# The first RMS norm of a two-layer decoder step: sums of squares by rows of x, and copies of x by two engines

## The chip, the core and the metric

The kernel runs on one core of a Trainium2 chip. TensorE (PE) multiplies, VectorE (DVE) and ScalarE (ACT) do the vector work, GpSimd (POOL) builds constants and issues some transfers, SyncE (SP) issues most transfers. The engines run side by side, each through its own instructions in their order, and meet at semaphores. The metric is the device time of one execution, in microseconds. Before the change it is 1342.11 us, the median of three runs (1341.56 to 1343.53).

## The reference, cut to what matters

One step of a two-layer decoder for a prompt of 256 tokens and 8 sequences of 8 sample tokens, 320 tokens of width 2048 in all, in fp32. Each layer norms its input, modulates it by values that come from the conditioning `c`, and runs a mixer (layer 0: window attention beside a gated recurrence; layer 1: a gated short convolution) between two large projections:

```python
def rms_norm(x, w):
    xf = x.astype(jnp.float32)
    y = xf * lax.rsqrt(jnp.mean(xf * xf, axis=-1, keepdims=True) + RMS_EPS)
    return (y * w.astype(jnp.float32)).astype(x.dtype)

cond = jax.nn.silu(c)
for layer in range(2):
    mod = cond @ ada_w[layer] + ada_b[layer]              # 2048 x 6144
    shift, scale, gate = jnp.split(mod, 3, axis=-1)
    h = rms_norm(x, norm_w[layer]) * (1 + scale) + shift
    x = x + gate * mixer(h)
```

## The kernel before, in words

Activations lie transposed: features on the 128 partitions, the 320 tokens along the row, so that x is 16 tiles of 128x320. Each weight matrix is streamed in quarters of 512 KB. ScalarE makes the high part of a quarter (`wh`, L1164), VectorE the rest (`wl`, L1595), and TensorE forms three products for each tile (L722 to L724: high by high, high by the activation's rest, rest by high). Activations are split in the same way into `hh` and `hl`; `low_part` (L1679) writes `hl` and releases the products.

The order on every engine is written out by hand, and the change is in the start, before the first projection product. There each engine goes through this:

- SyncE issues `c`, then x in its natural layout (`xnat`: tokens on partitions, 2048 columns, two tiles of 128 tokens and one of 64; L371, L372), then the first twelve of sixteen 512 KB loads of `ada_w`. The last four wait for the first four ada pieces of TensorE, and the first weight quarters stand behind them in the queue.
- TensorE transposes `c` (L740), two blocks of small vectors (L751, L752) and the convolution state (L755), and then x in eight pairs `j` of tiles: six transposes for each pair (L766), into the halves of the PSUM tensor `pproj` in turn. A pair waits until the pair two before it has been copied out (`xc_act`). From the fifth pair on an ada piece follows each pair (`ada_chunk`, `piece`, L629: the product of `cond` with 512 KB of `ada_w`). Then come four more pieces, the product of the norm (`norm_sum(0)`, L748: all ones by the sums of squares, which adds over the partitions and spreads the sum), eight more pieces and the selection (`ada_select(0)`, L733) that puts the first modulation values on the partitions.
- ScalarE evacuates the results of the small transposes (L1190, L1193, and `sct`, L1197), then squares each pair of x from PSUM into `xsq` (L1205) and copies the pair to its place in `acts` (L1206). Then it computes the roots by `Ln` and `Exp` (L1210, L1212, called by `token_rsqrt(0)`), copies the ada sums out (`ada_evac(0)`, L1177) and starts to split weights and to modulate.
- VectorE adds the squares tile by tile into `ssq` (L1641), scales the spread sums (L1654, in `token_norm`), improves the roots by one newton step (L1645 to L1649), multiplies two pairs of x by the roots (`first_normed`, L1683) and adds the biases to the modulation values (L1613, in `mod_first`). Then follow the modulation, `wl` and `hl`.

The second layer's norm uses the same helpers and is left as it is, but for its counts. Two lines carry the wait around which the order turns, TensorE's for a free bank:

```python
            if j >= 2:
                pe.wait_ge(xc_act, 2 * j - 2)
```

Of the kernel before, what the change touches and what calls it, by code (L numbers as in the profile page):

```python
# [29 lines left out]
ALU = mybir.AluOpType  # L30
ACT = mybir.ActivationFunctionType
# [3 lines left out]
P = 128  # L35
D = 2048
# [71 lines left out]
def hybrid_step_kernel(nc, a, o):  # L108
# [3 lines left out]
    def sem(name):  # L112
        return ctx.enter_context(nc.semaphore(name))
# [76 lines left out]
    m8 = cols(38, 1, WIN + NB * 72, NJ)  # L190
    xsq = soft[:, :].rearrange("p (a e t) -> p a e t", a=2, e=2)

# [51 lines left out]
    s_a1, s_a2 = [sem(f"ada_first1_landed{n}") for n in range(4)], [sem(f"ada_first2_landed{n}") for n in range(4)]  # L244
    s_xt = sem("x_transposed")
    s_ag = [sem(f"ada_gap_landed{n}") for n in range(2)]
    h_nrm, h_aff = sem("h_normed"), sem("h_affine")
    s_cst, s_vec, s_xin, s_cin, s_scin = (sem(x) for x in ("const_landed", "vec_landed", "x_landed", "c_landed", "sc_landed"))
    hi_ready, lo_ready, quarter_used = (sem(x) for x in ("hi_ready", "lo_ready", "quarter_used"))
# [11 lines left out]
    ss_done, ss_sum, ms_ready, rs_ready = sem("ss_done"), sem("ss_summed"), sem("ms_ready"), sem("rs_ready")  # L261
    sqr = sem("sq_ready")
    xc_act = sem("xt_written")
# [103 lines left out]
    def _(sp):  # L367
        sp.dma_start(cnat[0:1, 0, :], a["c_prompt"]).then_inc(s_cin, 16)
        sp.dma_start(cnat[1:NSEQ, 0, :], a["c_sample"]).then_inc(s_cin, 16)
        for t in range(2):  # L370
            sp.dma_start(xnat[:, t, :], a["x_prompt"][0, t * P:(t + 1) * P, :]).then_inc(s_xin, 16)  # L371
        sp.dma_start(xnat[0:NS, 2, :], a["x_sample"].rearrange("b j d -> (b j) d")).then_inc(s_xin, 16)  # L372
        def load_ada(G):
# [109 lines left out]
    def _(pool):  # L483
# [67 lines left out]
        pool.dma_start(ckn[:], a["cache_k"][0].rearrange("b s k d -> s b (k d)")).then_inc(k_in, 16)  # L551
        pool.wait_ge(xc_act, KC)
        pool.wait_ge(h_ready, KC)
# [68 lines left out]
    def _(pe):  # L622
# [120 lines left out]
        def norm_sum(layer):  # L743
            if layer == 0:
                pe.wait_ge(sqr, KC + 1)
            else:
                pe.wait_ge(ss_done, KC)
            mm(bank[2][:, 0:T], ones[:], ssq, start=True, stop=True).then_inc(ss_sum, 1)  # L748
# [7 lines left out]
        last.then_inc(s_tp, 1)  # L756
        pe.wait_ge(s_xin, 48)
        pe.wait_ge(cond_done, 1)
        for j in range(KC // 2):
            if j >= 2:  # L760
                pe.wait_ge(xc_act, 2 * j - 2)
            for e in range(2):
                c = 2 * j + e
                for t in range(3):
                    r = P if t < 2 else NS
                    last = tr(pproj[:, 2 * (j % 2) + e, t * P:t * P + r], xnat[0:r, t, c * P:c * P + P], ident[0:r, 0:r])  # L766
            last.then_inc(s_xt, 1)
            if j >= 4:
                ada_chunk(j - 4)
        ada_first(1)  # L770
        pe.wait_ge(consts, 2)
        norm_sum(0)
        for G in range(2, 4):
            ada_first(G)
        pe.wait_ge(vecs_done, 1)
        ada_select(0)
        pe.wait_ge(xc_act, KC)
        for n in range(2):
# [357 lines left out]
    def _(act):  # L1136
# [60 lines left out]
        A(sct[:], bank[3][:, 0:256].rearrange("p (c r) -> p c r", c=KC), ACT.Copy).then_inc(s_tpe, 3)  # L1197
        for j in range(KC // 2):
            act.wait_ge(s_xt, j + 1)
            ps = pproj[:, 2 * (j % 2):2 * (j % 2) + 2, 0:T]  # L1200
            if j == 0:
                act.wait_ge(cond_done, 1)
            if j >= 2:
                act.wait_ge(sqr, 2 * j - 1)
            A(xsq[:, j % 2], ps, ACT.Square).then_inc(h_sq, 2)  # L1205
            A(acts[:, C_X0 + 2 * j:C_X0 + 2 * j + 2, :], ps, ACT.Copy).then_inc(xc_act, 2)  # L1206

        def rsqrt(out, in_):

            st(A(out, in_, ACT.Ln))  # L1210
            st.settle()
            return A(out, out, ACT.Exp, scale=-0.5)  # L1212

        def token_rsqrt(layer):
# [236 lines left out]

        token_rsqrt(0)
        ada_evac(0)
# [116 lines left out]
    def _(dve):  # L1570
# [64 lines left out]
        tt(lb[:, 0, :], lbl, lbl, ALU.subtract).then_inc(lb_exp, 1)  # L1635
        V.memset(ssq, 0.0).then_inc(sqr, 1)
        for j in range(KC // 2):
            dve.wait_ge(h_sq, 2 * j + 2)
            for e in range(2):
                dve.wait_ge(sqr, 2 * j + e + 1)  # L1640
                tt(ssq, ssq, xsq[:, j % 2, e, :], ALU.add).then_inc(sqr, 1)  # L1641

# [8 lines left out]
        def token_norm(layer):  # L1651

            dve.wait_ge(ss_sum, layer + 1)
            tsc(hb[:, 0, :], bank[2][:, 0:T], 1.0 / D, EPS, ALU.mult, ALU.add).then_inc(ms_ready, 1)  # L1654
            dve.wait_ge(rs_ready, layer + 1)
            st(newton(rstd, hb[:, 0, :], hb[:, 1, :]))
            st.settle()
# [52 lines left out]
        st.settle()  # L1710
        token_norm(0)
        for j in range(2):
# [352 lines left out]
        def add_squares(u):  # L2065

            dve.wait_ge(h_sq, KC + u + 1)
            for m in range(2):
                tt(ssq, ssq, hb[:, m, :], ALU.add).then_inc(ss_done, 1)
                dve.wait_ge(ss_done, 2 * u + m + 1)  # L2070
# [170 lines left out]
```

## Time and profile before

| | |
|---|---|
| median of three runs | 1342.11 us |
| the profiled execution, device time | 1343.21 us |
| its span | 1341.6 us |
| TensorE busy | 1303.6 us, 97% of the span |
| VectorE busy | 740.4 us, 55% |
| ScalarE busy | 570.8 us, 43% |
| DMA | 281.80 MB, mean 210 GB/s |

The span runs from the first to the last instruction of the profiled execution; its device time lies around it. In the views, PE is the matmuls and PEld the weight loads that run beside them; L12 is line 12 of the kernel; `out<-in` names the tensors written and read; "idle before" is the time that the engine did nothing ahead of a row, with what ended it. Matmuls are pipelined and their ends are modelled, so the distance from one start to the next tells more than a duration. A transpose on TensorE is one matmul record here and a product of fp32 data is two.

### The profile page before, as it was taken

The page shows a single profiled execution, that of the slowest core. Times are in us where ns is not written, and L with a number is a line of the kernel's source. Part 1 is how long each engine was busy: PE and PEld are TensorE (multiplying, and loading weights), DVE is VectorE, ACT ScalarE, POOL GpSimd, SP SyncE. Part 2 cuts the span into 40 slices and gives each one's busy share as a digit, 9 for nine tenths or more (in the row PEclk, how much of TensorE's full clock was granted, in tenths as well). Part 3 has the DMA queues.
Part 4 walks back from the last instruction along what each step waited for, and adds up shares of the span by engine and source line. Part 5 has one row for each costly group of instructions (what it writes and reads, how often), then busy time and mean ns, then how long its engine had stood idle before and what let it go on. Part 6 is the DMA issues. An engine that isn't in the chain of part 4 may idle for free.

```text
span 1341.6 us, 25476 instructions
## 1 busy us (share of the span) xinstructions
PE 1303.6 (97%) x10250; PEld 1205.1 (90%) x10250; DVE 740.4 (55%) x1460; ACT 570.8 (43%) x855; POOL 84.1 (6%) x161
## 2 busy tenths in 40 slices
PE   5899999999999999999999899999999999999996
PEld 3688898888898989899998799999999999999996
DVE  2445577655868777756444844444535454444441
ACT  3443355465646565654233633333332333333331
POOL 5000012000011111000000000000000000000101
PEclk9999999999999999999999999999999999999999
DMA  9999896565666666577795365564646445454550
GB/s 307 330 374 340 289 341 212 171 217 171 211 200 224 225 222 236 192 236 271 261 374 194 93 207 155 191 204 143 216 138 212 142 142 156 144 154 144 165 167 30
DMA packets 198644, 281.80 MB, mean 210 GB/s; under 512 B 9690, under 2 KB 161731, under 8 KB 197907
## 3 DMA queue, kind: packets, MB, share of 16 engines
q1 hardware_dynamic: 192514, 258.58, 58.6%
q0 software_dynamic: 5744, 21.51, 4.9%
q8 instruction: 77, 1.26, 0.4%
q10 hardware_dynamic: 282, 0.23, 0.1%
q14 instruction: 27, 0.22, 0.1%
HBM read 269.66 MB, written 12.47 MB: 210 GB/s over the span
## 4 chain that ended last, share of the span: by engine, by line
PE 93%; DVE 2%; DMA 2%; ACT 1%; issue 1%; ACTq 0%; POOL 0%; POOLq 0%; DVEq 0%
PE pproj L654 16%; PE pproj L655 16%; PE pproj L656 16%; PE pproj L672 8%; PE pproj L674 7%; PE pproj L673 7%; PE bank L629 7%; PE pproj L722 2%; PE pproj L724 2%; PE pproj L723 2%; PE pproj L766 1%; PE bank L931 1%; DMA raw<-in_even_w_in 1%; DMA acts<-in_state_conv 1%; PE bank L986 1%; PE bank L959 1%
## 5 line engine op out<-in xcount | busy, mean ns | idle before, releaser
L654 PE MATMUL pproj<-hh,wh 128*128 128x320 f32 x1216 | 378.2, 311 | 5.6 <-DVE hl L1679 5.6
L655 PE MATMUL pproj<-hl,wh 128*128 128x320 f32 x1216 | 376.3, 309 | 0.0
L656 PE MATMUL pproj<-hh,wl 128*128 128x320 f32 x1216 | 376.2, 309 | 0.0
L1578 DVE TENSOR_TENSOR wl<-raw,wh 128x1024 fp32r<-128x1024 f32 x180 | 219.7, 1225 | 277.2 <-ACT wh L1145 275.4
L1145 ACT ACTIVATE wh<-raw 128x1024 fp32r<-128x1024 f32 x180 | 190.3, 1059 | 345.3 <-PE pproj L656 340.1
L654 PEld LDWEIGHTS pproj<-hh,wh 128*128 128x128 f32 x1216 | 228.7, 188 | 11.2 <-issue 8.0
L655 PEld LDWEIGHTS pproj<-hl,wh 128*128 128x128 f32 x1216 | 228.8, 188 | 0.0
L656 PEld LDWEIGHTS pproj<-hh,wl 128*128 128x128 f32 x1216 | 228.7, 188 | 0.0
L1164 ACT ACTIVATE wh<-raw 128x1024 fp32r<-128x1024 f32 x116 | 122.3, 1056 | 197.4 <-PE pproj L674 134.3
L672 PE MATMUL pproj<-hh,wh 128*128 128x320 f32 x640 | 205.6, 321 | 0.0
L674 PE MATMUL pproj<-hh,wl 128*128 128x320 f32 x640 | 197.7, 309 | 0.0
L673 PE MATMUL pproj<-hl,wh 128*128 128x320 f32 x640 | 197.6, 309 | 0.0
L1595 DVE TENSOR_TENSOR wl<-raw,wh 128x1024 fp32r<-128x1024 f32 x116 | 141.6, 1221 | 51.8 <-ACT wh L1164 51.4
L672 PEld LDWEIGHTS pproj<-hh,wh 128*128 128x128 f32 x640 | 120.1, 188 | 19.2 <-issue 17.7
L673 PEld LDWEIGHTS pproj<-hl,wh 128*128 128x128 f32 x640 | 120.3, 188 | 0.5
L674 PEld LDWEIGHTS pproj<-hh,wl 128*128 128x128 f32 x640 | 120.2, 188 | 0.0
L722 PE MATMUL pproj<-hh,wh 128*128 128x320 f32 x256 | 82.6, 323 | 3.9 <-DVE hl L1679 3.9
L723 PE MATMUL pproj<-hl,wh 128*128 128x320 f32 x256 | 79.7, 311 | 0.0
L724 PE MATMUL pproj<-hh,wl 128*128 128x320 f32 x256 | 79.7, 311 | 0.0
L654 PE MATMUL pproj<-yh,wh 128*128 128x320 f32 x256 | 79.7, 311 | 0.0
L656 PE MATMUL pproj<-yh,wl 128*128 128x320 f32 x256 | 79.1, 309 | 0.0
L655 PE MATMUL pproj<-yl,wh 128*128 128x320 f32 x256 | 79.1, 309 | 0.0
(333 smaller groups left out, 1568.8 us busy)
## 6 DMA issues: line engine op xcount, KB each, us to landing
adaw<-in_ada_w SPq DMA_DIRECT2D x152, 512.0 KB, 6.9
raw<-in_odd_w_in SPq DMA_DIRECT2D x128, 512.0 KB, 3.9
raw<-in_even_w_in SPq DMA_DIRECT2D x104, 512.0 KB, 5.3
ada<-in_ada_w SPq DMA_DIRECT2D x32, 512.0 KB, 9.0
raw<-in_even_w_out SPq DMA_DIRECT2D x32, 512.0 KB, 5.8
raw<-in_odd_w_out SPq DMA_DIRECT2D x32, 512.0 KB, 3.6
s<-in_state_hgrn POOLq DMA_DIRECT2D x8, 512.0 KB, 5.4
out_sh_s<-s POOLq DMA_DIRECT2D x8, 512.0 KB, 4.4
```

The source lines that it names most:

```text
L654: mm(out, wh[:, q, k, cs], oph[:, kk, :], start=(kk == 0), stop=False)
L655: mm(out, wh[:, q, k, cs], opl[:, kk, :], start=False, stop=False)
L656: last = mm(out, wl[:, q, k, cs], oph[:, kk, :], start=False, stop=(kk == KC - 1))
L672: mm(out, wh[:, n % 4, k, cs], hh[:, kk, :], start=(kk == 0), stop=False)
L673: mm(out, wh[:, n % 4, k, cs], hl[:, kk, :], start=False, stop=False)
L674: last = mm(out, wl[:, n % 4, k, cs], hh[:, kk, :], start=False, stop=(kk == KC - 1))
L722: mm(out, wh[:, n % 4, k, cs], hh[:, kk, :], start=(k == 0), stop=False)
L723: mm(out, wh[:, n % 4, k, cs], hl[:, kk, :], start=False, stop=False)
L1145: A(wh[:, q], raw[:, q], ACT.Copy).then_inc(hi_ready, 1)
L1164: A(wh[:, n % 4], raw[:, n % 4], ACT.Copy).then_inc(hi_ready, 1)
L1578: tt(wl[:, q], raw[:, q], wh[:, q].bitcast(F32), ALU.subtract).then_inc(lo_ready, 1)
L1595: tt(wl[:, n % 4], raw[:, n % 4], wh[:, n % 4].bitcast(F32), ALU.subtract).then_inc(lo_ready, 1)
```

## The change

The sums of squares of the first norm are taken from `xnat`, with tokens on the partitions: ScalarE squares each of the three row tiles in one pass over its 2048 columns (into `xjunk`, which nothing reads) and accumulates the row sums into a column of `rows_ss`. The three passes stand where ScalarE's loop over pairs began, behind `sct`. VectorE scales the three columns, ScalarE takes `Ln` and `Exp` of them, VectorE does the newton step and multiplies the identity by each column (`diag`), and TensorE multiplies all ones by the three diagonals, which spreads the roots over the partitions along the row. This `spread` stands behind the transposes of x and the fourth ada piece; `norm_sum(0)` behind the eighth is gone. VectorE copies the spread roots to `rstd`.

The squares and adds by pairs are gone. The copies of x go to ScalarE for even pairs and to VectorE for odd pairs; TensorE's wait for a free bank names the engine that copies the pair two before. ScalarE's first copy waits for the three row sums and its root passes stand between its first and its second copy; VectorE's first copy follows the scaling, its next ones follow the diagonals. The waits for the landing of x have a semaphore for each row tile.

```diff
     vnat1 = cols(36, 1, P, 96)
     vnat2 = cols(37, 1, P, 91)
     m8 = cols(38, 1, WIN + NB * 72, NJ)
-    xsq = soft[:, :].rearrange("p (a e t) -> p a e t", a=2, e=2)
+    xjunk = cols(52, 1, D)
+    diag = soft[:, 0:3 * P].rearrange("p (t k) -> p t k", t=3)
+    rows_ss, rows_ms, rows_y, rows_t = (stmp[:, 4 * n:4 * n + 3] for n in range(4))
 
 
     def scratch(name, shape, off):
...
     s_aq = [sem(f"ada_landed{n}") for n in range(4)]
     s_a1, s_a2 = [sem(f"ada_first1_landed{n}") for n in range(4)], [sem(f"ada_first2_landed{n}") for n in range(4)]
     s_xt = sem("x_transposed")
+    s_xn = [sem(f"x_landed{n}") for n in range(3)]
+    xc_dve, row_sums, diag_done, spread = (sem(n) for n in ("xt_written_dve", "row_sums", "row_roots_diagonal", "row_roots_spread"))
     s_ag = [sem(f"ada_gap_landed{n}") for n in range(2)]
     h_nrm, h_aff = sem("h_normed"), sem("h_affine")
-    s_cst, s_vec, s_xin, s_cin, s_scin = (sem(x) for x in ("const_landed", "vec_landed", "x_landed", "c_landed", "sc_landed"))
+    s_cst, s_vec, s_cin, s_scin = (sem(x) for x in ("const_landed", "vec_landed", "c_landed", "sc_landed"))
     hi_ready, lo_ready, quarter_used = (sem(x) for x in ("hi_ready", "lo_ready", "quarter_used"))
     h_sq, xc_new, lb_exp = sem("squared"), sem("x1_written"), sem("lb_exp")
     hp_out = sem("prompt_state_stored")
...
     csig, cond_done = sem("csig"), sem("cond_done")
     stored, x1_loaded = sem("x_and_conv_state_stored"), sem("x_reloaded")
     ss_done, ss_sum, ms_ready, rs_ready = sem("ss_done"), sem("ss_summed"), sem("ms_ready"), sem("rs_ready")
-    sqr = sem("sq_ready")
     xc_act = sem("xt_written")
     z_sig, z_psum, z_done = sem("z_sigmoid"), sem("z_scaled"), sem("z_gated")
 
...
         sp.dma_start(cnat[0:1, 0, :], a["c_prompt"]).then_inc(s_cin, 16)
         sp.dma_start(cnat[1:NSEQ, 0, :], a["c_sample"]).then_inc(s_cin, 16)
         for t in range(2):
-            sp.dma_start(xnat[:, t, :], a["x_prompt"][0, t * P:(t + 1) * P, :]).then_inc(s_xin, 16)
-        sp.dma_start(xnat[0:NS, 2, :], a["x_sample"].rearrange("b j d -> (b j) d")).then_inc(s_xin, 16)
+            sp.dma_start(xnat[:, t, :], a["x_prompt"][0, t * P:(t + 1) * P, :]).then_inc(s_xn[t], 16)
+        sp.dma_start(xnat[0:NS, 2, :], a["x_sample"].rearrange("b j d -> (b j) d")).then_inc(s_xn[2], 16)
         def load_ada(G):
 
             for s in range(4):
...
 
         pool.wait_ge(quarter_used, 18)
         pool.dma_start(ckn[:], a["cache_k"][0].rearrange("b s k d -> s b (k d)")).then_inc(k_in, 16)
-        pool.wait_ge(xc_act, KC)
+        pool.wait_ge(xc_act, KC // 2)
+        pool.wait_ge(xc_dve, KC // 2)
         pool.wait_ge(h_ready, KC)
         pool.dma_start(xspill, acts[:, C_X0:C_X0 + KC, :].rearrange("p c t -> p (c t)")).then_inc(stored, 16)
 
...
         last.then_inc(s_tp, 1)
 
         def norm_sum(layer):
-            if layer == 0:
-                pe.wait_ge(sqr, KC + 1)
-            else:
-                pe.wait_ge(ss_done, KC)
+            pe.wait_ge(ss_done, KC)
             mm(bank[2][:, 0:T], ones[:], ssq, start=True, stop=True).then_inc(ss_sum, 1)
 
         pe.wait_ge(s_vec, 16 * 9)
...
         for c in range(KC):
             last = tr(bank[3][:, 16 * c:16 * c + 16], scnat[:, 0, c * P:c * P + P], ident[0:16, 0:16])
         last.then_inc(s_tp, 1)
-        pe.wait_ge(s_xin, 48)
+        for t in range(3):
+            pe.wait_ge(s_xn[t], 16)
         pe.wait_ge(cond_done, 1)
         for j in range(KC // 2):
             if j >= 2:
-                pe.wait_ge(xc_act, 2 * j - 2)
+                pe.wait_ge(xc_dve if j % 2 else xc_act, 2 * (j // 2))
             for e in range(2):
                 c = 2 * j + e
                 for t in range(3):
...
             last.then_inc(s_xt, 1)
             if j >= 4:
                 ada_chunk(j - 4)
-        ada_first(1)
-        pe.wait_ge(consts, 2)
-        norm_sum(0)
-        for G in range(2, 4):
+        pe.wait_ge(diag_done, 1)
+        for t in range(3):
+            r = P if t < 2 else NS
+            last = mm(bank[2][:, t * P:t * P + r], ones[0:r, :], diag[0:r, t, 0:r], start=True, stop=True)
+        last.then_inc(spread, 1)
+        for G in range(1, 4):
             ada_first(G)
         pe.wait_ge(vecs_done, 1)
         ada_select(0)
-        pe.wait_ge(xc_act, KC)
+        pe.wait_ge(xc_act, KC // 2)
+        pe.wait_ge(xc_dve, KC // 2)
+        pe.wait_ge(consts, 2)
         for n in range(2):
             early_quarter(n)
 
...
         A(lb[:, 1, :], lb[:, 0, :], ACT.Exp).then_inc(lb_exp, 1)
         act.wait_ge(s_tp, 3)
         A(sct[:], bank[3][:, 0:256].rearrange("p (c r) -> p c r", c=KC), ACT.Copy).then_inc(s_tpe, 3)
-        for j in range(KC // 2):
+        for t in range(3):
+            r = P if t < 2 else NS
+            act.wait_ge(s_xn[t], 16)
+            if t:
+                act.wait_ge(row_sums, t)
+            A(xjunk[0:r, 0, :], xnat[0:r, t, :], ACT.Square, accum_out=rows_ss[0:r, t:t + 1]).then_inc(row_sums, 1)
+
+        def x_tiles(j):
+
             act.wait_ge(s_xt, j + 1)
             ps = pproj[:, 2 * (j % 2):2 * (j % 2) + 2, 0:T]
-            if j == 0:
-                act.wait_ge(cond_done, 1)
-            if j >= 2:
-                act.wait_ge(sqr, 2 * j - 1)
-            A(xsq[:, j % 2], ps, ACT.Square).then_inc(h_sq, 2)
             A(acts[:, C_X0 + 2 * j:C_X0 + 2 * j + 2, :], ps, ACT.Copy).then_inc(xc_act, 2)
+        act.wait_ge(row_sums, 3)
+        x_tiles(0)
 
         def rsqrt(out, in_):
 
             st(A(out, in_, ACT.Ln))
             st.settle()
             return A(out, out, ACT.Exp, scale=-0.5)
+
+        act.wait_ge(ms_ready, 1)
+        rsqrt(rows_y, rows_ms).then_inc(rs_ready, 1)
+        for j in (2, 4, 6):
+            x_tiles(j)
 
         def token_rsqrt(layer):
             act.wait_ge(ms_ready, layer + 1)
...
             act.wait_ge(xc_new, u + 1)
             A(hb, acts[:, ds(C_X1 + 2 * u, 2), :], ACT.Square).then_inc(h_sq, 1)
 
-        token_rsqrt(0)
         ada_evac(0)
         split_early(0)
         for j in range(2):
...
 
         dve.wait_ge(vecs_done, 1)
         tt(lb[:, 0, :], lbl, lbl, ALU.subtract).then_inc(lb_exp, 1)
-        V.memset(ssq, 0.0).then_inc(sqr, 1)
-        for j in range(KC // 2):
-            dve.wait_ge(h_sq, 2 * j + 2)
-            for e in range(2):
-                dve.wait_ge(sqr, 2 * j + e + 1)
-                tt(ssq, ssq, xsq[:, j % 2, e, :], ALU.add).then_inc(sqr, 1)
+        st(V.memset(rows_ss[64:128, 2:3], 1.0))
 
         def newton(y, m, t):
 
...
 
         def token_norm(layer):
 
-            dve.wait_ge(ss_sum, layer + 1)
+            dve.wait_ge(ss_sum, layer)
             tsc(hb[:, 0, :], bank[2][:, 0:T], 1.0 / D, EPS, ALU.mult, ALU.add).then_inc(ms_ready, 1)
             dve.wait_ge(rs_ready, layer + 1)
             st(newton(rstd, hb[:, 0, :], hb[:, 1, :]))
...
         st.settle()
         st(tsc(lb[:, 3, :], lb[:, 2, :], -1.0, 1.0, ALU.mult, ALU.add))
         st.settle()
-        token_norm(0)
+
+        def x_tiles(j):
+
+            dve.wait_ge(s_xt, j + 1)
+            ps = pproj[:, 2 * (j % 2):2 * (j % 2) + 2, 0:T]
+            V.tensor_copy(acts[:, C_X0 + 2 * j:C_X0 + 2 * j + 2, :], ps).then_inc(xc_dve, 2)
+        dve.wait_ge(row_sums, 3)
+        st.settle()
+        tsc(rows_ms, rows_ss, 1.0 / D, EPS, ALU.mult, ALU.add).then_inc(ms_ready, 1)
+        x_tiles(1)
+        dve.wait_ge(ms_ready, 1)
+        dve.wait_ge(rs_ready, 1)
+        st(newton(rows_y, rows_ms, rows_t))
+        st.settle()
+        for t in range(3):
+            r = P if t < 2 else NS
+            last = tsc(diag[0:r, t, 0:r], ident[0:r, 0:r], rows_y[0:r, t:t + 1], None, ALU.mult)
+        last.then_inc(diag_done, 1)
+        for j in (3, 5, 7):
+            x_tiles(j)
+        dve.wait_ge(spread, 1)
+        st(V.tensor_copy(rstd, bank[2][:, 0:T]))
+        st.settle()
+        dve.wait_ge(xc_act, KC // 2)
+        dve.wait_ge(xc_dve, KC // 2)
         for j in range(2):
             first_normed(j)
         mod_first(0)
...
 
         def add_squares(u):
 
-            dve.wait_ge(h_sq, KC + u + 1)
+            dve.wait_ge(h_sq, u + 1)
             for m in range(2):
                 tt(ssq, ssq, hb[:, m, :], ALU.add).then_inc(ss_done, 1)
                 dve.wait_ge(ss_done, 2 * u + m + 1)
```

## Rows read from the trace of the kernel before

**Rows 1.** Chain of waits, 14 to 60 us (start us, us, what ran; x is the records).

```profile
6.04 9.76 DMA acts<-in_state_conv
...
15.85 1.89 PE bank L755 x16
17.74 9.13 PE pproj L766 x30
...
27.88 1.83 PE pproj L766 x6
...
35.39 3.90 PE bank L629 x40
39.30 0.73 PE bank L748 x2
40.03 3.64 PE bank L629 x64
...
43.69 0.39 ACT adas L1177
...
44.22 0.62 PE bank L733 x4
...
48.74 0.49 PE pproj L722
```

**Rows 2.** Order of time, VectorE, 38 to 47 us (start, us, what, idle before).

```profile
40.14 0.49 DVE L1654 TENSOR_SCALAR norm<-bank 128x320 f32<-128x320 f32 x1 [2.19 <-PE bank L748]
...
43.99 0.82 DVE L1683 TENSOR_TENSOR soft<-acts,norm 128x640 f32<-128x640 f32 x1
44.86 0.30 DVE L1613 TENSOR_TENSOR mods<-bank,vecs 128x36 f32<-128x36 f32 x2
```

**Rows 3.** Order of time, ScalarE, 15 to 24 us.

```profile
17.84 0.38 ACT L1197 ACTIVATE sct<-bank 128x256 f32<-128x256 f32 x1 [1.57 <-PE bank L755]
19.65 0.70 ACT L1205 ACTIVATE soft<-pproj 128x640 f32<-128x640 f32 x1 [1.43 <-PE pproj L766]
20.25 0.70 ACT L1206 ACTIVATE acts<-pproj 128x640 f32<-128x640 f32 x1
```

**Rows 4.** Line L372, transfer of x_sample: its issue and its time to landing.

```profile
L372 SPq DMA_DIRECT2D acts<-in_x_sample x1: 553/553/553, 2.6 to 2.6; - x1
...
DMA to landing us min/median/max: 13.5/13.5/13.5
```

**Rows 5.** Groups by line and shape, ScalarE (count, busy us, mean ns, idle before).

```profile
L1164 ACT ACTIVATE wh<-raw 128x1024 fp32r<-128x1024 f32 x116 | 122.3, 1056 | 197.4 <-PE pproj L674 134.3 <-PE pproj L724 37.5 <-DMA raw<-in_even_w_in 25.0
...
L1450 ACT ACTIVATE norm<-acts 128x640 f32<-128x640 f32 x8 | 5.9, 736 | 26.0 <-DVE acts L2054 26.0
...
L1266 ACT ACTIVATION_READ_ACCUMULATOR p<-p,stmp 128x1 f32 x20 | 3.7, 187 | 0.0
```

**Rows 6.** Order of time, ScalarE, 253 to 255 us: an accumulating pass.

```profile
253.68 0.41 ACT L1266 ACTIVATE p<-p,stmp 128x129 f32<-128x129 f32 x1 [1.05 <-DVE stmp L1810]
253.99 0.19 ACT L1266 ACTIVATION_READ_ACCUMULATOR p<-p,stmp 128x1 f32 x1
```

**Rows 7.** Windows, 46 to 56 us (busy us and records by engine, granted clock, DMA).

```profile
46.00:48.00 2.00, 0.00 (x0) 0.00 (x0) 1.90 (x5) 1.91 (x4) 0.00 (x0) 1.00 1.05 388
...
50.00:52.00 2.00, 2.00 (x9) 1.70 (x8) 1.95 (x3) 1.38 (x2) 0.00 (x0) 0.50 1.10 353
...
54.00:56.00 2.00, 2.00 (x16) 2.00 (x15) 0.61 (x1) 1.75 (x2) 0.00 (x0) 1.00 1.05 386
```

**Rows 8.** Order of time, TensorE, 26 to 45 us.

```profile
36.18 3.12 PE L629 MATMUL bank<-ada,cond 128*32 128x256 f32 x32
...
39.96 1.93 PE L629 MATMUL bank<-ada,cond 128*32 128x256 f32 x32
```

**Rows 9.** Waits of TensorE, whole span (total us, times, longest).

```profile
PE pproj L654 <- DVE hl L1679: 5.6, 4, 3.5
...
PE bank L822 <- ACT kct L1255: 2.2, 1, 2.2
```

## The prediction

> **What bounds the kernel now.** I read the profile's shares first: TensorE is busy 97% of the span, so only what stops or prolongs it counts. The change touches nothing behind the first projection products, so the second view is the chain of waits up to the first of them, L722 at 48.74 us [rows 1]. The reader is to see that from 15.85 to 43.67 us every piece of that chain is TensorE's: the small transposes of L755, the 48 transposes of x (L766) with four ada pieces (L629) among them, four more ada pieces, the norm's product (L748), eight ada pieces. Then come the copy of the ada sums (L1177), the selection (L733) and some VectorE and ScalarE work. The norm's vector arithmetic is not in the chain. The third view shows how close it is: VectorE's second `first_normed` ends at 43.99 + 0.82 = 44.81 us, and the selection that VectorE also needs ends at 44.22 + 0.62 = 44.84 us [rows 1, 2]. If the norm took no time at all, L1613 could start 0.02 us earlier than its 44.86.
>
> The transposes are bound by TensorE itself. The first 30 take 9.13 us without a break, 0.304 us each [rows 1]. ScalarE's square and copy of the first pair begin at 19.65 and end at 20.25 + 0.70 = 20.95 us [rows 3], while TensorE wants that bank back after 12 transposes, at 17.74 + 12 x 0.304 = 21.39 us. The evacuation is 0.44 us early, so halving it buys nothing.
>
> **The change part by part.** *Removed:* eight squares of 128x640 on ScalarE, sixteen VectorE adds, the six norm passes of 128x320 (0.49 us for L1654), and the 0.73 us product of L748. All but the product lie beside TensorE's transposes or pieces [rows 1, 2, 3], so they give nothing back beyond the 0.02 us above.
>
> *Squares of x by rows.* They stand on ScalarE behind the evacuation `sct` (L1197), which waits for L755 and so for a DMA that lands at 6.04 + 9.76 = 15.80 us [rows 1]. That evacuation ends at 17.84 + 0.38 = 18.22 us [rows 3]. The last x transfer is issued at 2.60 us and lands 13.5 us later, at 16.1 us [rows 4], so x has landed and the squares follow back to back from 18.22. One is 128x2048 (or 64x2048, the same number of columns). A square of 640 columns in SBUF takes 0.736 us and a pass over 1024 takes 1.056 us, so a column costs 0.833 ns and 2048 take 0.736 + 1408 x 0.000833 = 1.91 us [rows 5]. Each is followed by the read of the accumulator, 0.187 us [rows 5], which starts 0.10 us before the pass ends [rows 6], and by a wait for its own predecessor, for which I take 0.05 us: 2.05 us each. Bounds: 1.81 us if read and wait vanish in the overlap, 2.24 us if the read is added whole and the wait is as long as the hand-over from ScalarE to TensorE at 44.08 to 44.22, 0.14 us [rows 1]. I take 2.05 because the accumulating row is the nearest. Three are 6.15 us (5.4 to 6.7) and end at 24.37 us.
>
> The Trainium skill ("ScalarE: Activation LUTs", section "What ACT_TABLE_LOAD costs") gives about 1.99 us for a pass of 2048 columns with a bias operand; by it the three would be some 0.24 us longer. No row here has a pass of that size.
>
> *Who waits.* ScalarE's first copy of x, `x_tiles(0)`, now stands behind the three squares, and TensorE's third pair waits for it (`xc_act` of 2): 24.37 + 0.70 for the copy [rows 3] + 0.14 hand-over = 25.21 us instead of 21.39. TensorE stands still for **3.82 us** (3.1 to 4.4 by the bounds above). Queued behind that wait are the six remaining pairs, all sixteen ada pieces, the selection and the first product; and SyncE's loads, since the last four early ada loads wait for pieces and the first three weight loads stand behind them. All of these shift together. VectorE's first copy, `x_tiles(1)`, waits for the same sums, but TensorE needs it only 12 x 0.304/2 = 1.83 us later, at 27.0 us; a 128x640 pass of VectorE takes 0.82 us [rows 2], so it is done by about 25.6 with the scaling of three columns ahead of it. ScalarE's second copy, `x_tiles(2)`, stands behind its two root passes on three columns, which wait for VectorE's scaling; even at 0.7 us each they end by 26.7, and TensorE finishes the third pair only at 25.21 + 1.83 = 27.04, so there is no second wait. From there the old rhythm of TensorE holds.
>
> *Spread.* Three products of 128, 128 and 64 columns replace one of 320: the same columns, in six records instead of two. I take +0.1 us. Bounds: -0.1 us, and +1.1 us if each record cost a whole transpose of 0.304 us (1.82 against 0.73) [rows 1]. The wait for the diagonal ahead of it is free: the newton steps and the three multiplies are six VectorE passes of at most 128 columns, which even at L1654's 0.49 us each end before 30, and TensorE gets there only after the last transposes and the fourth piece, near 40.0 us.
>
> *Behind it.* The copy of the roots (0.49 us, as L1654 [rows 2]) and two `first_normed` (1.64 us) start near 41.2 and end near 43.4 us, while the selection, shifted, ends near 48.7. The norm is well hidden; and nothing is gained by that, since the pieces are what ends last. The 0.02 us of the tie come back.
>
> **Sum:** 3.82 + 0.10 - 0.02 = **+3.9 us**. The profiled execution took 1343.21 us with a span of 1341.6 us; it would become 1347.1. It stands 1.1 us above the median of the three runs, and I put the difference on the median: 1342.11 + 3.9 = **1346.0 us**.
>
> **Rivals.** *The pause lowers TensorE's clock.* The granted clock reads 1.00 at 46 to 48 us and 0.50 at 50 to 52 us, after TensorE had done nothing but the short selection between 43.67 and 48.74 [rows 1, 7]: its lower level of 1.2 GHz. At 50 to 52 us 9 products fit in 2 us, at 54 to 56 us 16 [rows 7]. If the new pause of 3.8 us does the same to the transposes behind it, a stretch of that kind costs about 1.8 us (half of 48.74 to some 52.4): 1347.8 us; if the clock stayed down for all 36 remaining transposes, 36 x 0.304 = 10.9 us, 1356.9. Against it: the ada pieces at 36.18 take 3.12 us for 32 records and the same work at 39.96 takes 1.93 [rows 8], so TensorE's pace already is the low one before 36 us, whatever the granted clock reads there, and the pause has nothing to take away. Chance 0.10.
>
> The Trainium skill ("TensorE: Matmul & The Clock Gate", section "Why this matters for your kernels") warns that an idle break between bursts of matmuls takes the clock back to half; rows 7 agree for the break before 48.74, and by that rule the change would lose more than its pause.
>
> *The clock gives the pause back* (not slower). The two slow stretches could fall away if, with the times shifted, the clock rose earlier and did not fall before the first product. The five pieces from 35.39 take 3.90 us where eight later ones take 3.64, that is 0.455 each: 3.90 - 5 x 0.455 = 1.6 us to gain; the stretch at half clock is another 1.8. Both together give 1346.0 - 3.4 = 1342.6 us. It decides if the granted clock is 1.00 at the first L722 product and the first pieces already run at 0.46 us. For it speaks only that the pieces now run without the norm's product among them; against it, that the break before the first product stays as long as it was. Chance 0.10, of which 0.03 for a gain beyond 0.2%.
>
> *The pause is absorbed later, or does not come.* TensorE's later waits on other engines are 5.6 us (L654) and 2.2 us (L822) [rows 9]; a delay would vanish there only if what they wait for ran on an absolute timetable, but both follow TensorE's own products. Or the squares run "as x lands": ScalarE idles 1.57 us right before `sct` and for long before that, and with the squares done by 18 us TensorE would not wait, for 1342.2 us; but its order puts them behind `sct` [rows 3]. Chance 0.08, of which 0.02 faster.
>
> **How the numbers follow.** The forecast, a pause of about 3.8 us that nothing returns, has 0.72; of it 0.05 falls within 0.2% (2.7 us, about what a measurement of this kernel can tell from no change). Slower by over 0.2%: 0.67 + 0.10 = 0.77; within: 0.05 + 0.07 + 0.06 = 0.18; faster: 0.03 + 0.02 = 0.05. Its own range is 1346.0 - 1.0 and + 1.4 from the bounds of squares and spread, widened by about 1 us, as the three runs spread over 2 us. Upwards it takes in the cheap end of the first rival; downwards it stops short of 1342.6: 1343.5 to 1348.2.
>
> **What would show it.** In the changed profile: the first square at about 18.2 us, three of about 2.0 us; TensorE idle between 21.4 and 25.2 with ScalarE's copy as the releaser; the selection's end near 48.7 and the first L722 product near 52.6 us; `first_normed` done some 5 us before the selection. I am wrong if TensorE's wait is under 3 us, if the transposes behind it change their 0.304 us, or if the first product comes at 52.6 and the end does not move with it.

## The result: 6.6 us slower, 2.7 us more than forecast

The changed kernel takes 1349.12 us (median of six runs, 1347.66 to 1349.82); the kernel before, timed beside it, 1342.41 (1341.56 to 1344.33). The ratio is 1.0049, with a 95% interval of 1.0038 to 1.0061, so 5.1 to 8.2 us. The forecast was 1346.0 us, 1343.5 to 1348.2: the sign is right, the size is not. The profiled execution took 1349.3 us with a span of 1347.6, 6.0 us more than the span before; it began its transposes 1.15 us earlier, which no edit explains (below).

**The profile after.** The chain of waits of the changed kernel, which answers to [rows 1] (start us, us, what ran):

```profile
23.24 0.71 ACT acts L1215
...
23.99 5.55 PE pproj L768 x18
29.55 1.01 PE bank L633 x8
...
38.07 1.01 PE bank L633 x8
39.08 1.77 PE bank L775 x6
40.84 7.59 PE bank L633 x96
...
48.98 0.62 PE bank L737 x4
...
53.51 0.61 PE pproj L726
```

ScalarE's copy L1215 is now in the chain, ahead of the third pair (18 transposes and the first piece behind it). The row of 96 records is the surprise: the twelve pieces behind the spread take 7.59 us. With the fourth piece (1.01) that is 8.60 us for 13 pieces, where before they were 3.90 + 3.64 = 7.54 [rows 1]. The spread takes 1.77 us against 0.73 for L748.

ScalarE in order of time, as [rows 3]:

```profile
16.69 0.38 ACT L1203 ACTIVATE sct<-bank 128x256 f32<-128x256 f32 x1 [1.56 <-PE bank L756]
16.97 1.90 ACT L1209 ACTIVATE acts<-acts 128x2048 f32<-128x2048 f32 x1
18.77 0.19 ACT L1209 ACTIVATION_READ_ACCUMULATOR acts<-acts 128x1 f32 x1
19.06 1.91 ACT L1209 ACTIVATE acts<-acts 128x2048 f32<-128x2048 f32 x1
...
21.15 1.91 ACT L1209 ACTIVATE acts<-acts 64x2048 f32<-64x2048 f32 x1
...
23.24 0.70 ACT L1215 ACTIVATE acts<-pproj 128x640 f32<-128x640 f32 x1
```

and the longest wait of TensorE for another engine that was not there before (total us, times, longest):

```profile
PE pproj L768 <- ACT acts L1215: 3.7, 1, 3.7
```

The squares are 1.90 to 1.91 us long and 2.09 us apart; the three and the copy hold TensorE for 3.75 us. VectorE in order of time, as [rows 2]:

```profile
42.15 0.82 DVE L1693 TENSOR_TENSOR soft<-acts,norm 128x640 f32<-128x640 f32 x1
49.63 0.30 DVE L1628 TENSOR_TENSOR mods<-bank,vecs 128x36 f32<-128x36 f32 x2 [6.66 <-PE bank L737]
```

The second normed pair ends at 42.97, and VectorE then idles 6.66 us until the selection: the norm is off the path by a wide margin, and TensorE's pieces end last, as they did before. The windows that answer to [rows 7] (busy us and records by engine, granted clock third from the end):

```profile
50.00:52.00 2.00, 0.00 (x0) 0.00 (x0) 1.90 (x6) 1.39 (x3) 0.00 (x0) 1.00 1.05 338
52.00:54.00 2.00, 0.49 (x2) 0.52 (x3) 1.30 (x2) 1.91 (x4) 0.00 (x0) 0.54 1.03 347
54.00:56.00 2.00, 2.00 (x9) 1.82 (x8) 1.60 (x2) 2.00 (x3) 0.00 (x0) 0.50 0.99 342
...
58.00:60.00 2.00, 2.00 (x13) 2.00 (x12) 0.73 (x1) 0.15 (x1) 0.00 (x0) 0.76 1.02 352
```

The clock falls to half as before, but the products run at half from 53.5 to 59.1 us, 5.6 us, where it was 48.7 to 52.4, 3.7 us.

The two profiles add up, each term read from the two chains:

| | before, us | after, us | difference |
|---|---|---|---|
| first transpose starts | 17.67 | 16.52 | -1.15 |
| from there to the fourth piece (35.39, 38.07) | 17.72 | 21.55 | +3.83, of it 3.75 the wait |
| 13 pieces | 7.54 | 8.60 | +1.06 |
| norm product, spread | 0.73 | 1.77 | +1.04 |
| selection's end | 44.84 | 49.60 | +4.76, the sum to 0.02 |
| first ada pieces behind the first products | 57.70 | 63.34 | +5.64, so 0.88 more |
| span | 1341.6 | 1347.6 | +6.0 |

The start depends on when the convolution state lands, at 15.80 us before and about 14.7 after. No edit here touches that load, and it landed between 13.4 and 16.2 us in the profiles of this document, so I take the 1.15 us as chance. The 0.3 us between the last two rows are added between 560 and 575 us.

### The profile page after: what moved, and what is told of

It is laid out like the page before. It is cut to its first block, busy times and chain, and to the rows that moved or that the text cites. A ratio compares the mean times of both kernels' runs of the same rounds, so it can differ in the third digit from the quotient of the medians.

```text
span 1347.6 us, 25467 instructions
## 1 busy us (share of the span) xinstructions
PE 1308.0 (97%) x10254; PEld 1208.4 (90%) x10254; DVE 735.5 (55%) x1452; ACT 567.9 (42%) x849; POOL 83.8 (6%) x161
## 4 chain that ended last, share of the span: by engine, by line
PE 93%; DVE 2%; ACT 1%; DMA 1%; issue 1%; POOL 0%; ACTq 0%; POOLq 0%; DVEq 0%
PE pproj L658 16%; PE pproj L660 16%; PE pproj L659 16%; PE pproj L676 8%; PE pproj L678 7%; PE pproj L677 7%; PE bank L633 7%; PE pproj L726 2%; PE pproj L728 2%; PE pproj L727 2%; PE bank L937 1%; PE pproj L768 1%; DMA raw<-in_even_w_in 1%; PE bank L992 1%; PE bank L965 1%; PE bank L856 1%
```

## The experiments

The quoted text under each edit is what was expected before it ran. Each kernel was timed beside the kernel before; ratios are to it, with a 95% interval behind each. The median of the kernel before moved from 1341.94 to 1343.13 us between the batches (the pause alone and the filler among the transposes ran on another chip), so ratios are compared and not medians.

**Copies between the squares.** ScalarE's copies of pairs 0 and 2 move into its loop over the squares, VectorE's copies of pairs 1 and 3 ahead of its wait for the sums.

```diff
+            if t < 2:
+                x_tiles(2 * t)
         act.wait_ge(row_sums, 3)
-        x_tiles(0)
...
-        for j in (2, 4, 6):
+        for j in (4, 6):
...
+        for j in (1, 3):
+            x_tiles(j)
         dve.wait_ge(row_sums, 3)
...
-        x_tiles(1)
...
-        for j in (3, 5, 7):
+        for j in (5, 7):
```

> The changed kernel with the copies of x taken between the squares: ScalarE does square 0, copy 0, square 1, copy 2, square 2; VectorE copies pairs 1 and 3 before it waits for the row sums. Theory A (the 6.7 us are a pause of 3.75, 1.04 more for the spread products, and about 1.9 of slow pieces and slow first products): TensorE's wait for ScalarE's copy at the third pair goes, no other wait comes in its place, and the time is 3.75 us under the changed kernel's 1349.1, about 1345.4 us, 3 us over the kernel before; the slow part may move by up to 1.8 us either way since everything comes 3.75 us earlier. Rival B (the pause itself costs what follows it: the clock is slow after it because TensorE stood still): all but the spread's 1.04 us goes, 1343.4 us. Rival C (the pause is only a slack that the ada loads would have taken anyway): TensorE waits for a load in its place, and the time stays at 1349.

1.0023 (1.0013 to 1.0033), against 1.0049 with the pause: 3.5 us less, give or take 2. The chain:

```profile
16.66 9.13 PE pproj L768 x30
...
34.32 1.01 PE bank L633 x8
35.33 1.77 PE bank L775 x6
37.10 6.39 PE bank L633 x96
```

Thirty transposes run in 9.13 us without a break, exactly as before the change, and TensorE no longer waits for a copy. The pause is worth about what it lasts. What is left, 3.1 us (1.7 to 4.4), is behind the transposes, where the spread still takes 1.77 us: theory A; B (1 us over the kernel before, below the interval) and C fall.

**One spread product.**

```diff
-        for t in range(3):
-            r = P if t < 2 else NS
-            last = mm(bank[2][:, t * P:t * P + r], ones[0:r, :], diag[0:r, t, 0:r], start=True, stop=True)
-        last.then_inc(spread, 1)
+        mm(bank[2][:, 0:T], ones[:], soft[:, 0:T], start=True, stop=True).then_inc(spread, 1)
...
-            last = tsc(diag[0:r, t, 0:r], ident[0:r, 0:r], rows_y[0:r, t:t + 1], None, ALU.mult)
+            last = tsc(diag[:, t, 0:r], ident[:, 0:r], rows_y[:, t:t + 1], None, ALU.mult)
```

> The changed kernel with the three spread products made one: the three diagonals lie side by side over all 128 partitions (the third padded with zero rows), and one product of 320 columns spreads them, in two records instead of six. Theory A: the spread takes 0.7 us instead of 1.77, and the pause of 3.75 us stays; 1.0 us less than the changed kernel, 1348.1 us; if the six short records are also what held the clock down through the pieces behind them, the pieces 5 to 12 take 4.5 instead of 5.9 us and the time is 1346.6 us. Rival: the columns count and not the records; the spread stays at 1.7 us and the time at 1349.1.

1.0032 (1.0020 to 1.0044): 2.3 us less than the changed kernel, though the intervals overlap. In the chain:

```profile
38.66 1.37 PE bank L773 x2
40.03 6.49 PE bank L633 x96
```

The same product, in two records of 320 columns, took 0.73 us as L748 in [rows 1] and takes 1.37 here. So, by one profile each, the records are only 0.40 us of the 1.04; the other 0.64 is the pace of TensorE at that place. Theory A had 0.7 for the spread and the rival 1.7; the measured 1.37 lies between them. The pieces behind it are 1.10 us shorter than in the changed kernel; in the kernel with the copies between the squares, where the spread is the same six records, they are 1.20 shorter, so this difference can't be put down to the records.

**Spread behind the eighth piece.**

```diff
                 ada_chunk(j - 4)
+        ada_first(1)
         pe.wait_ge(diag_done, 1)
...
-        for G in range(1, 4):
+        for G in range(2, 4):
             ada_first(G)
```

> The changed kernel with the spread moved from behind the fourth ada piece to behind the eighth, where the kernel before had its norm product. The work is the same. Theory A (the slow stretch of the pieces lasts until TensorE has run them without a break, and the short spread products do not count): pieces 4 to 8 run in one row from 38.0 us, the clock rises some 3 us earlier than in the changed kernel, pieces 5 to 12 take about 4.6 instead of 5.9 us of TensorE and the spread under 1.4: 1.0 to 1.7 us less, about 1347.7 us. Rival D (the instant of the rise has nothing to do with where the spread stands): no change, 1349.1 us, and the rise in the profile at the same time as before.

1.0042 (1.0028 to 1.0055), 0.9 us less with the intervals on top of each other: by time inconclusive. The chain has a part of what was looked for:

```profile
39.61 4.42 PE bank L633 x40
44.03 1.22 PE bank L776 x6
45.25 3.63 PE bank L633 x64
```

The same three products take 1.22 us instead of 1.77, under the 1.4 of theory A. The 13 pieces take 8.05 instead of 8.60, less than half of the 1.3 us that A expected. Pieces and spread together are 9.27 instead of 10.37. One profile and this interval do not exclude D.

**Three terms undone together.** The two edits to the spread and the copies between the squares, in one kernel.

> The changed kernel with three of its terms taken out together: the copies of x between the squares (no pause), one spread product instead of three, and that product behind the eighth ada piece. What is left of the change is the sums by rows and the copies by two engines. Theory A (pause, spread products and the slow pieces behind them are all of the loss): within 0.1% of the kernel before, 1342.4 to 1343.5 us, and the pieces and the spread together at 8.3 us as in the kernel before (10.4 in the changed one). Rival F (something else of the change costs, as VectorE's copies of x out of PSUM or the waits on three semaphores): 1 to 2 us stay, 1344 to 1345 us.

1.0002 (0.9993 to 1.0011):

```profile
34.17 3.32 PE bank L633 x40
37.49 0.74 PE bank L774 x2
38.23 3.63 PE bank L633 x64
```

Pieces and product take 7.69 us. The sums by rows and the copies by two engines neither cost nor gain anything that shows by themselves (from 0.9 us less to 1.5 us more): theory A; no more than 1.5 us is left for F. This kernel differs from the one with the copies between the squares in the two edits to the spread alone, 1.0002 against 1.0023: by time they are worth 2.8 us, give or take 1.8.

**The pause alone, in the kernel before.**

```diff
...
+        act.wait_ge(s_xin, 48)
+        for t in range(3):
+            r = P if t < 2 else NS
+            if t:
+                act.wait_ge(row_sums, t)
+            A(xjunk[0:r, 0, :], xnat[0:r, t, :], ACT.Square, accum_out=stmp[0:r, t:t + 1]).then_inc(row_sums, 1)
+        act.wait_ge(row_sums, 3)
         for j in range(KC // 2):
             act.wait_ge(s_xt, j + 1)
```

> The kernel before with the pause alone: the three squares of x by rows (2048 columns, accumulated, read by nothing) ahead of ScalarE's loop over pairs; the norm, its product and the copies as before. ScalarE's first copy then also has its own square of the pair ahead of it, so the pause is 0.6 us longer than the changed kernel's: 4.3 us. Theory A (a pause costs its length and leaves the pace of what follows alone): 4.3 us more, about 1346.8 us, with the pieces and the norm product together still near 8.3 us. Rival B (the pause also slows what follows): the pieces and the norm product take over 9 us and the time is 1348 us or more. Rival C (a later slack takes the pause in): under 1345 us.

1.0037 (1.0025 to 1.0049), 5.0 us, the median 1346.86. TensorE's wait and the chain behind it:

```profile
PE pproj L768 <- ACT acts L1215: 4.2, 1, 4.2
```

```profile
37.53 3.33 PE bank L631 x40
40.86 0.73 PE bank L750 x2
41.60 3.64 PE bank L631 x64
```

A wait of 4.2 us, and pieces and product in 7.70 us, no more than without it. The pause costs its length, and in this profile it does not slow what follows: theory A. The time alone does not exclude B, the pieces do.

**Filler in the gap before the first product**, once in the changed kernel and once in the kernel before:

```diff
         ada_select(0)
+        pe.wait_ge(s_tpe, 3)
+        for _ in range(14):
+            mm(bank[3][:, 0:P], ones[:], ones[:], start=True, stop=True)
```

> The changed kernel with 14 products of ones by ones into an unused bank between the selection and the first projection product, where TensorE otherwise stands still for 3.9 us; their results are not read. Theory A (the first products at half rate, 53.5 to 59.1 us in the changed kernel, are slow because TensorE stood still, and cost half of that stretch): the granted clock stays at 1.00, the first products run at 0.15 us instead of 0.27 from the start, and the time falls by 2.5 us to about 1346.6 us. Rival E (the first products are slow for want of operands, not clock): no change, 1349.1 us, or up to 0.5 us more where the last filler products delay the first real one.

> The kernel before with the 14 filler products between the selection and the first projection product alone. Theory A: the first products run at 0.15 us from the start instead of 0.27 up to 52.4 us; since VectorE's second low part comes 1.7 us behind its first, some of that is lost again: 1.0 to 1.5 us less, about 1341.5 us, while the changed kernel with the same filler lost its longer slow stretch (2.0 us). Rival E (first products slow for want of operands): no change, 1343 us.

In the changed kernel 1.0035 (1.0022 to 1.0047), some 1.9 us less; in the kernel before 0.9996 (0.9987 to 1.0004), 0.5 us less, not told from nothing. The windows of the changed kernel with filler:

```profile
52.00:54.00 2.00, 1.28 (x11) 1.12 (x11) 1.59 (x2) 1.91 (x4) 0.00 (x0) 1.00 1.04 362
54.00:56.00 2.00, 1.39 (x9) 1.13 (x9) 1.30 (x2) 2.00 (x3) 0.00 (x0) 1.00 1.02 329
```

and its first products in order of time (start us, us):

```profile
54.03 0.31 PE L727 MATMUL pproj<-hl,wh 128*128 128x320 f32 x1
54.17 0.31 PE L728 MATMUL pproj<-hh,wl 128*128 128x320 f32 x1
```

The granted clock stays at 1.00 and the products follow each other at 0.15 us from the first on, so the slow first products are the clock's and not for want of operands; E falls. A part of the gain is lost again: behind the filler TensorE waits for VectorE's two low parts, 0.7 us that are left of the old gap and 0.6 us that are new. That the changed kernel gains more fits its longer slow stretch; 1.9 and 0.5 us with these intervals do not settle it.

**Filler in the kernel before at both idle places**: as above, and 20 such products behind L740, while TensorE waits for the small loads.

> The kernel before with products of ones by ones that nothing reads: 20 while TensorE waits for the first small loads (from 6 us on) and 14 between the selection and the first projection product. Theory A (the transposes of x at 0.304 us each, and the pieces up to the eighth, are slow because the clock is at its lower level until 38.6 us, and the first products for the same reason): the transposes go to 0.15 to 0.2 us, TensorE then waits for ada loads (the last of the first twelve lands near 31 us, the last four follow the pieces), the selection ends near 39 instead of 44.8, and the time falls by 5 to 8 us, to 1335 to 1338 us. Rival G (transposes do not hold the clock up, or are slow for another reason): 0.304 us stays, and only the filler ahead of the first products gives something, about 1.5 us, 1341.5 us.

0.9985 (0.9974 to 0.9996), a median of 1340.15 us: faster, but by 2 us and not by 5 to 8. The windows and the chain:

```profile
15.50:18.00 2.50, 2.34 (x13) 1.33 (x12) 0.48 (x1) 1.60 (x4) 2.29 (x4) 1.00 1.05 388
19.00:23.00 4.00, 4.00 (x14) 1.99 (x13) 2.19 (x6) 2.86 (x5) 3.07 (x6) 0.50 1.05 386
23.00:35.00 12.00, 12.00 (x76) 5.08 (x79) 5.02 (x13) 5.21 (x9) 0.00 (x0) 0.50 1.05 369
36.00:40.00 4.00, 4.00 (x69) 2.21 (x66) 2.01 (x5) 0.94 (x2) 0.00 (x0) 1.00 0.99 330
```

```profile
15.55 1.16 PE pproj L768 x6
...
18.13 5.32 PE pproj L768 x18
```

This shows the pace that the kernel before hides. With the clock at 1.00, six transposes take 1.16 us. Then the clock falls to 0.50 at 18.4 us, although TensorE has run transposes since 14.38 with one break of 0.29 us, and 18 take 5.32 us; that is the 0.30 us of [rows 1], where the view still read 1.00. It stays at 0.50 through transposes and single pieces until 35.5. So the transposes of the kernel before, at that same pace, ran at the lower level, 1.2 GHz, and the clock came up only in the long run of pieces behind them. That inference rests on the pace alone, as the view reads 1.00 there. Rival G comes nearer than A.

**The squares as x lands, with both fillers**: the squares of the prompt's tiles ahead of the first small evacuations, the third behind the first copy, one spread product behind the eighth piece. The edit shown is ScalarE's; VectorE's first two copies move ahead of its scaling and its diagonals, and the edits to the spread and the fillers are those above.

```diff
         nc.scalar.preload_act_table_set("natural_log_exp_and_others")
+        for t in range(2):
+            square_rows(t)
         act.wait_ge(s_tp, 2)
...
         x_tiles(0)
+        square_rows(2)
+        act.wait_ge(row_sums, 3)
+        x_tiles(2)
```

> The changed kernel with the squares of the two prompt tiles ahead of ScalarE's first small evacuations (as x lands, at 9 and 12 us), the third behind the first copy, one spread product behind the eighth piece, and both fillers of the kernel before with fillers. Theory A (what the change takes off the path, VectorE's 4.7 us from the norm product to the second normed pair, only counts once TensorE is quick): as fast as the kernel before with both fillers or up to 2 us faster, 1333.5 to 1337 us. Rival G (transposes stay slow): about 1341 us. Rival H (ScalarE, with three squares and four copies, or the ada loads, set the end in both): within 0.5 us of the kernel before with both fillers.

0.9981 (0.9970 to 0.9992), 1339.51 us: the lowest median here, 2.6 us below the kernel before, but within 0.7 us of the kernel before with the same fillers, from which it is not told apart. ScalarE, in order of time, and the transposes in the chain:

```profile
8.21 1.91 ACT L1208 ACTIVATE acts<-acts 128x2048 f32<-128x2048 f32 x1
...
11.66 1.91 ACT L1208 ACTIVATE acts<-acts 128x2048 f32<-128x2048 f32 x1 [1.45 <-DMA acts<-in_x_prompt]
...
14.68 0.38 ACT L1217 ACTIVATE sct<-bank 128x256 f32<-128x256 f32 x1 [0.36 <-PE bank L758]
15.83 0.70 ACT L1223 ACTIVATE acts<-pproj 128x640 f32<-128x640 f32 x1 [0.77 <-PE pproj L770]
16.43 1.90 ACT L1208 ACTIVATE acts<-acts 64x2048 f32<-64x2048 f32 x1
```

```profile
14.59 7.45 PE pproj L770 x30
```

Two squares are over before `sct`, in time that was idle, and the pause is gone: 30 transposes run without a break. Within them, at 17.3 us, the granted clock falls to 0.50. By time this is the outcome of rival H, though what ends last in both chains is the pieces and not what H named; the lower end of theory A, no gain, can't be told from it.

**Filler among the transposes** of that kernel:

```diff
                     last = tr(pproj[:, 2 * (j % 2) + e, t * P:t * P + r], xnat[0:r, t, c * P:c * P + P], ident[0:r, 0:r])
+                mm(bank[2][:, 0:P], ones[:], ones[:], start=True, stop=True)
```

> The kernel e7_lands_filler_both with one more product of ones by ones behind every three transposes of x (16 in all), into a bank that is not yet in use. Theory A (transposes alone do not hold the clock up, products among them do): the granted clock stays at 1.00 from its first rise on, six transposes and two such products take about 1.65 us instead of the 1.83 of six slow transposes, the pieces take 0.46 us each from the first, and the selection ends some 3 to 4 us earlier; 1336 to 1337 us, less if the last ada loads hold it up. Rival I (one product for three transposes is not enough): the clock falls all the same, each of the 16 costs 0.45 us at the lower level, and the time is about 7 us more, 1346 us.

1.0056 (1.0040 to 1.0071), 1350.86 us. Rival I:

```profile
17.00:31.00 14.00, 14.00 (x52) 9.69 (x55) 3.12 (x12) 4.29 (x7) 4.29 (x9) 0.50 0.93 332
31.00:43.00 12.00, 12.00 (x54) 6.30 (x46) 1.31 (x2) 0.70 (x1) 0.00 (x0) 0.50 0.37 131
43.00:47.00 4.00, 4.00 (x41) 1.79 (x40) 0.34 (x1) 0.00 (x0) 0.00 (x0) 0.52 0.42 122
47.00:52.00 5.00, 4.58 (x74) 2.27 (x66) 2.05 (x3) 0.35 (x2) 0.00 (x0) 1.00 0.99 335
```

```profile
17.09 0.72 PE bank L771 x2
17.81 0.72 PE pproj L770 x3
```

The clock stays at 0.50 from 17 us to nearly 47 and nothing is won. Each of the 16 products takes 0.72 us of the chain; with three transposes that is 1.44 us, where three alone take 0.91, so a product costs 0.53 and not the 0.45 that was expected. Against the kernel without them (0.9981) the ratio is some 10 us higher, not 7.

## Why the prediction was half right

- *The pause*, forecast at 3.82 us from a start of the squares at 18.22, squares of 1.91 and 2.05 us from one to the next: 3.75 us measured, squares of 1.90 to 1.91, 2.09 apart. Taking it out gives 3.5 us back, putting it alone into the kernel before costs 5.0 (3.4 to 6.6) for a wait of 4.2. This step holds. The 1.99 us that I quoted is the Trainium skill's figure for a bias given as an operand ("ScalarE: Activation LUTs", section "What ACT_TABLE_LOAD costs"), and these squares are called without a bias. The same section's form for immediate scale and bias, 186 ns and 0.833 ns a column, gives an estimate of 1.89 us, and the trace agrees with 1.90 to 1.91.
- *The norm is off the path and nothing is gained by that*: holds; VectorE idles 6.66 us before the selection.
- *The spread, +0.1 us*, is the first step that failed. It measured +1.04, at the far end of its bounds. I took the price from L748's 0.73 us, but L748 ran behind the eighth piece, where TensorE was already quick, and the spread stands behind the fourth, where it is still slow: the very same product took 1.37 us there. By one profile each, 0.64 of the 1.04 us is the place and 0.40 the six records. [rows 8] held this: the pieces at 36.18 were 1.6 times as long as those at 39.96, and I used them to argue that the pause had nothing to take away, not to price the product that moved into the slow stretch.
- *The shift of everything behind it without a change of pace* ("the old rhythm of TensorE holds") failed with it, and the two together took the time out of the range: I gave the slow stretch no term, and the 13 pieces took 1.06 us more. Pieces and product together took 8.27, 7.69, 8.79 and 7.70 us in four profiles with one product behind the eighth piece (before, three terms undone, filler in the gap of the kernel before, pause alone), 10.37, 9.17 and 10.58 in the three with three products behind the fourth (changed, copies between, changed with filler): 8.1 against 10.0 on average, 1.9 us for a spread that was to cost 0.1. The kernels with one of the two edits lie between, 8.87 (one product) and 9.27 (behind the eighth); those with both fillers, also with one product behind the eighth piece, took 8.40 and 8.56. By time the two edits to the spread are worth 2.8 us (1.0 to 4.6). Why the pieces behind the spread run slow for longer is not shown. Within one order of work pieces and product differ by up to 1.4 us, by the instant at which the pace doubles; the range should have held that. Its upper end was also added up short: the bounds of squares and spread give +1.6 us and not +1.4, and widened by 1 us that is 1348.6, still below the measured 1349.1.
- *The sum*: in the profiles 3.75 + 1.9 is 5.7 us; by time, taking out the pause and then the two edits to the spread gives back 3.5 + 2.8 = 6.3 us. Both lie within the measured 5.1 to 8.2. A further candidate is the first products at half clock for 5.6 us instead of 3.7 (0.88 us in the two profiles). That stretch lasted 3.7 and 3.1 us in the kernel before without and with the pause, and some 4.4 to over 6 us in the other kernels without filler there; the longest is in the kernel with three terms undone, which by the ratio takes no longer than the kernel before. So whether this part belongs to the change or to chance stays open.
- *Rivals.* The pause does not lower the pace behind it, as the profile of the pause alone shows. The rule that I set beside that rival (the Trainium skill, "TensorE: Matmul & The Clock Gate", section "Why this matters for your kernels") agrees with the gap before the first products, where filler kept the clock at 1.00, and found nothing to take at the pause. The clock gave nothing back. Nothing was absorbed later: from about 600 us on the two traces run a constant 5.95 us apart.
- *The signs of being wrong* could not catch what failed: the wait was 3.75 us, the transposes behind it took 0.31 us each, and the end moved with the pieces. None of them asked for the pace of the pieces.

## What to carry to other kernels

Price a product that is moved by the pace at its new place, read from rows of the same shape on both sides of the move, and not by its old duration. Where an engine executes in order, look at what stands behind a new block of work there: six microseconds of squares were harmless for the norm and held up TensorE through one copy of 0.7 us. Taking work off a path gains nothing as long as another chain ends at the same time; here they stood 0.03 us apart.

## What the runs showed of the hardware

The granted clock in the view reads 1.00 up to its first recorded fall, also where the pace is the lower one: the transposes took 0.30 us each at a shown 1.00 in the kernel before and at a shown 0.50 with filler. With filler ahead of the transposes the clock fell to 0.50 while TensorE ran them, at 18.4 us in the kernel before and at 17.3 us in the kernel with the squares as x lands, there within 30 transposes without a break. One product behind every three of them did not bring it back. A product of fp32 ones by ones of 128 columns took 0.72 us at the lower level between transposes, and 14 of them 3.4 us, 0.24 each, at the upper level in the gap. An accumulating square of 2048 columns took 1.90 to 1.91 us, and three that wait for each other started 2.09 us apart.
